# Raw value projections with the root applied to their transposes, and a reordered queue of early loads

### What does this kernel compute?

```python
def rmsnorm(x, g):
    y = x * rsqrt(mean(x * x, -1) + EPS)
    return y * g

def mixer(u, S0, pool_prev, ...):              # u = rmsnorm(x, norm_mix)
    q, k, v, g, p, ga, gb = split(u @ w_in)    # widths 512, 512, 1024, 1024, 512, 1024, 1024
    q, k = rotary(q), rotary(k) * RET_DK ** -0.5
    o, S_new = retention(q, k, v, S0)          # chunks of 128 rows, 4 heads
    o = groupnorm(o) * ret_gn
    ya = (silu(g) * o) @ w_ret_branch
    yb = (pool_mix(p) @ pool_w * pool_scale) @ w_pool_branch
    return (sigmoid(ga) * ya + sigmoid(gb) * yb) @ w_out, S_new, pool_new

h = x + mixer(rmsnorm(x, norm_mix), ...)
y = rmsnorm(h + moe(rmsnorm(h, norm_ffn), ...), norm_final)
# moe: top 4 of 32 experts; h = x @ w_gate_up[e] (1024 x 2048); clamped SwiGLU; @ w_down[e] (1024 x 1024)
```

### What does the change do?

Value tiles (n below K0 = 8) are projected from `x_raw`: the turned rows times the norm weights only, without the reciprocal root. `x_raw` lies in a part of the ring that is free until the experts' first chunk. VectorE multiplies by the root of each row when it copies the turned values to `v_tok` and `v_few`. ScalarE writes `x_raw` straight from PSUM, VectorE keeps `x_kept` and later makes `u_T` from `x_raw` and the roots. The sums of squares come from batch statistics on VectorE for all three row tiles, in place of two Square passes on ScalarE. The roots are spread by TensorE after tile 0 (`turn_roots`), with the turned parameters behind them. The norm weights have a transpose of their own. The first chunk of `w_in` comes in two halves. The constants are asked for behind chunk 3, and the states after chunk 3 has landed.

```diff
+        x_raw = ring[:, 0:KD * NA].rearrange("p (k t) -> p k t", k=KD)
@@ SyncE
+                    if i == 0:
+                        sp.dma_start(dst[:, 0:KD // 2], src[:, 0:KD // 2]).then_inc(first_half_in, 16)
+                        dst, src = dst[:, KD // 2:], src[:, KD // 2:]
...
-                if i == 1:
+                if i == MIX_SLOTS - 1:
                     sp.dma_start(mix_consts[:, :], ins["consts"][:, N_KEPT:]).then_inc(consts_in, 16)
                     sp.dma_start(consts[:, EARLY:], ins["consts"][:, EARLY:N_KEPT]).then_inc(consts_in, 16)
@@ GpSimd, ahead of the four states
+            pool.wait_ge(wmix_in[MIX_SLOTS - 1], 16)
@@ TensorE
+            few = NS + NM
+            for t in range(2):
+                pe.wait_ge(x_in[t], 16)
                 for k in range(KD):
+                    last = pe.transpose(psum[:, 4 + k // 2, (2 * (k % 2) + t) * P:(2 * (k % 2) + t + 1) * P],
+                                        tok[:, t, k * P:(k + 1) * P], ident)
...
+                if t == 0:
+                    pe.wait_ge(norm_in, 16)
+                    pe.transpose(psum[:, 2, 0:KD], rows[0:KD, 0:P], ident[0:KD, 0:KD]).then_inc(norm_turned, 1)
+            pe.wait_ge(x_in[2], 32)
+            for k in range(KD):
+                last = pe.transpose(psum[:, 3, k * few:(k + 1) * few], tok[0:few, 2, k * P:(k + 1) * P],
+                                    ident[0:few, 0:few])
+            last.then_inc(few_turned, 1)
+            def turn_roots():
+                pe.wait_ge(kept, 5)
+                pe.wait_ge(rstd_ready, 1)
+                for t, n in enumerate((P, P, few)):
+                    last = mm(psum[:, 3, t * P:t * P + n], rstd[0:n, t:t + 1].broadcast_to([n, P]), ident[0:n, 0:n],
+                              start=True, stop=True)
+                last.then_inc(rstd_turned, 1)
+                pe.wait_ge(rows_in, 3 * 16)
+                pe.transpose(psum[:, 3, 384:384 + 28], rows[0:28, 0:P], ident[0:28, 0:28]).then_inc(params_turned, 1)
...
-                    x, nk = u_T, KD
+                    x, nk = x_raw if n < K0 else u_T, KD
...
+                    pe.wait_ge(first_half_in, 16)       # n == 0
+                    pe.wait_ge(few_scaled, 1)
+                if n == K0:
+                    pe.wait_ge(u_ready, KD)
                 for k in range(nk):
                     if n == 0:
-                        pe.wait_ge(u_ready, k + 1)
+                        if k == KD // 2:
+                            pe.wait_ge(wmix_in[0], 16)
+                        pe.wait_ge(raw_scaled, k + 1)
                     last = mm(o[:, 0:width], w[:, k, cols:cols + P], x[:, k, 0:width], start=k == 0, stop=k == nk - 1)
...
                 last.then_inc(tile_done, 1)
+                if n == 0:
+                    turn_roots()
@@ ScalarE
-            for t in range(2):
-                act_e.wait_ge(x_in[t], 16)
-                A(squares, tok[:, t], ACT.Square, accum_out=sumsq[:, t:t + 1]).then_inc(sq_done, 1)
...
+            act_e.wait_ge(norm_ready, 1)
+            for k in range(KD):
+                act_e.wait_ge(x_turned, k // 2 * 2 + 2)
+                A(x_raw[:, k, 0:NPR], psum[:, 4 + k // 2, (k % 2) * NPR:(k % 2 + 1) * NPR], ACT.Copy,
+                  scale=norm_mix[:, k:k + 1]).then_inc(raw_scaled, 1)
+            act_e.wait_ge(sq_done, 1)
+            A(rms, sumsq[:, 0:3], ACT.Sqrt, bias=const("eps")[:, 0:1]).then_inc(rms_done, 1)
@@ VectorE, copies of turned values
-                    V.tensor_copy(v_tok[:, :, c], ps[:, 0:2 * P].rearrange("p (t c) -> p t c", t=2))
+                    V.tensor_tensor(v_tok[:, :, c], ps[:, 0:2 * P].rearrange("p (t c) -> p t c", t=2),
+                                    rstd[:, 0:2].rearrange("p (t c) -> p t c", c=1).broadcast_to([P, 2, P]), ALU.mult)
@@ VectorE, at the start
+            for t in range(2):
+                dve.wait_ge(x_in[t], 16)
+                for n in range(2):
+                    step(V.bn_stats(row_stats[:, t, n], tok[:, t, n * 512:(n + 1) * 512]))
+                if t == 0:
+                    dve.wait_ge(norm_turned, 1)
+                    V.tensor_copy(norm_mix, psum[:, 2, 0:KD]).then_inc(norm_ready, 1)
...
+            V.tensor_tensor(x_raw[:, :, NPR:NA], psum[:, 3, 0:KD * few].rearrange("p (k c) -> p k c", k=KD),
+                            norm_mix.rearrange("p (k c) -> p k c", c=1).broadcast_to([P, KD, few]),
+                            ALU.mult).then_inc(few_scaled, 1)
             for n in range(2):
+                step(V.bn_stats(row_stats[:, 2, n], tok[:, 2, n * 512:(n + 1) * 512]))
+            for t in range(3):
+                step(V.bn_aggr(row_moments[:, t], row_stats[:, t].rearrange("p n s -> p (n s)")))
...
+            V.tensor_copy(x_kept[:, :, NPR:NA], psum[:, 3, 0:KD * few].rearrange("p (k c) -> p k c", k=KD)).then_inc(
+                kept, 1)
+            for k in range(0, KD, 2):
+                dve.wait_ge(raw_scaled, k + 2)
+                V.tensor_copy(x_kept[:, k:k + 2, 0:NPR], psum[:, 4 + k // 2].rearrange("p (k c) -> p k c", k=2)).then_inc(
+                    kept, 1)
             dve.wait_ge(rms_done, 1)
             V.reciprocal(rstd, rms).then_inc(rstd_ready, 1)
...
+                V.tensor_tensor(u_T[:, k], x_raw[:, k], psum[:, 3, 0:NA], ALU.mult).then_inc(u_ready, 1)
```

More of the change, by code:

```diff
@@ L235, in unit @@
             return ring[:, u * UNIT:(u + 1) * UNIT]
+        x_raw = ring[:, 0:KD * NA].rearrange("p (k t) -> p k t", k=KD)
+        assert KD * NA <= SLOT
         early = [4 * UNIT]
@@ L315, in build @@
         win = win_all.rearrange("p (s t) -> p s t", s=2)
-        rstd_row = win_all[:, 0:NA]
         pooled = msb("pooled", PG * NT).rearrange("p (g t) -> p g t", g=PG)
@@ L329, in build @@
         logit_parts = msb("logit_parts", NT)
-        squares = qk[:, D:2 * D]
+        first_stats = msb("first_stats", 36 + 6)
+        row_stats = first_stats[:, 0:36].rearrange("p (t n s) -> p t n s", t=3, n=2)
+        row_moments = first_stats[:, 36:42].rearrange("p (t s) -> p t s", t=3)
         squares_last, squares_sum = (sc[:, a:a + 3 * P] for a in (0, 3 * P))
@@ L378, in build @@
         stored, y_out = sem("stored"), sem("y_out")
-        cleared, sq_done, rms_done, rstd_ready, rstd_turned, rstd_row_ready = (
-            sem(n) for n in ("cleared", "sq_done", "rms_done", "rstd_ready", "rstd_turned", "rstd_row_ready"))
+        cleared, sq_done, rms_done, rstd_ready, rstd_turned = (
+            sem(n) for n in ("cleared", "sq_done", "rms_done", "rstd_ready", "rstd_turned"))
         params_turned, params_ready, x_turned, u_ready, kept = (
             sem(n) for n in ("params_turned", "params_ready", "x_turned", "u_ready", "kept"))
+        norm_in, norm_turned, norm_ready, few_turned, raw_scaled, few_scaled, first_half_in = (
+            sem(n) for n in ("norm_in", "norm_turned", "norm_ready", "few_turned", "raw_scaled", "few_scaled",
+                             "first_half_in"))
         tile_done, act_took, dve_took = sem("tile_done"), sem("act_took"), sem("dve_took")
@@ L391, in build @@
             sem(n) for n in ("y_squared", "y_turned", "xn_ready", "router_ready", "totals_done"))
-        squares_summed, sq_few = sem("squares_summed"), sem("sq_few")
+        squares_summed = sem("squares_summed")
         parts_done, parts_took = sem("parts_done"), sem("parts_took")
@@ L526, in _ @@
                 mix_chunk(i)
-                if i == 1:
+                if i == MIX_SLOTS - 1:
                     sp.dma_start(mix_consts[:, :], ins["consts"][:, N_KEPT:]).then_inc(consts_in, 16)
                     sp.dma_start(consts[:, EARLY:], ins["consts"][:, EARLY:N_KEPT]).then_inc(consts_in, 16)
+                if i == MIX_SLOTS + 3:
+                    sp.wait_ge(u_ready, KD)
                 if i in (MIX_SLOTS + 3, MIX_SLOTS + 5):
@@ L798, in _ @@
             pe.wait_ge(ident_in, 16)
-            for t in range(3):
-                pe.wait_ge(x_in[t], 32 if t == 2 else 16)
+            few = NS + NM
+            for t in range(2):
+                pe.wait_ge(x_in[t], 16)
                 for k in range(KD):
-                    last = pe.transpose(psum[:, k, t * P:(t + 1) * P], tok[:, t, k * P:(k + 1) * P], ident)
-                    if t == 2:
+                    last = pe.transpose(psum[:, 4 + k // 2, (2 * (k % 2) + t) * P:(2 * (k % 2) + t + 1) * P],
+                                        tok[:, t, k * P:(k + 1) * P], ident)
+                    if t == 1:
                         last.then_inc(x_turned, 1)
[L806 to L814, removed]
+                if t == 0:
[15 more added lines that the diff above has]
+                pe.transpose(psum[:, 3, 384:384 + 28], rows[0:28, 0:P], ident[0:28, 0:28]).then_inc(params_turned, 1)
             for n in range(T_END):
@@ L848, in _ @@
                         pe.wait_ge(dve_took, T_OUT - T_YB)
[L849 to L854, removed]
+                if n > 0:
```

(66 more changed lines are left out.)

### What does the profiler show before the change?

The page is one execution under the profiler, slowest core; times in us unless marked ns, Lnnn a source line. Parts: engine busy times, 40 slices in busy tenths (PEclk is TensorE's granted clock), DMA queues, the critical chain, the costliest instruction groups (busy, mean ns, idle before and its releaser), DMA issues.

```text
span 1228.2 us, 14689 instructions
## 1 busy us (share of the span) xinstructions
PE 1184.3 (96%) x5910; PEld 624.1 (51%) x5910; DVE 291.6 (24%) x663; ACT 144.8 (12%) x288; POOL 46.3 (4%) x82
## 2 busy tenths in 40 slices
PE   8999999999999999999989999999998999999996
PEld 6888678877443444444434434343443444444432
DVE  2233311223122122121213221223121222212212
ACT  2122111002101101000101010010100000000112
POOL 3023310000000000000000000000000000000000
PEclk9999999999999999999989999999998999999999
DMA  9752776474999999999999999999999999999995
GB/s 313 243 206 80 250 251 225 138 274 154 414 384 418 429 428 427 429 429 429 427 429 429 429 429 429 428 428 427 427 429 427 431 428 429 429 427 430 427 419 207
DMA packets 65886, 450.85 MB, mean 367 GB/s; under 512 B 4433, under 2 KB 35453, under 8 KB 40752
## 3 DMA queue, kind: packets, MB, share of 16 engines
q1 hardware_dynamic: 62416, 438.95, 86.6%
q0 software_dynamic: 3088, 10.77, 2.7%
q10 hardware_dynamic: 344, 0.61, 0.1%
HBM read 444.46 MB, written 6.08 MB: 367 GB/s over the span
## 4 chain that ended last, share of the span: by engine, by line
PE 70%; DMA 27%; DVE 1%; SPq 1%; issue 0%; ACT 0%; POOL 0%; DVEq 0%; POOLq 0%
DMA ring<-in_w_down 26%; PE psum L923 20%; PE psum L934 18%; PE psum L858 18%; PE psum L1006 5%; PE psum L994 2%; DMA ring<-in_w_in 2%; PE psum L1035 1%; PE psum L1036 1%; PE psum L741 0%; PE psum L1023 0%; PE psum L756 0%; PE psum L879 0%; PE psum L924 0%; DVE normed L1782 0%
## 5 line engine op out<-in xcount | busy, mean ns | idle before, releaser
L923 PE MATMUL psum<-ring,x_T 128*64 128x512 f32 x768 | 350.1, 599 | 0.6 <-DVE x_T L1612 0.3
L924 PE MATMUL psum<-ring,x_T 128*64 128x512 f32 x768 | 350.1, 599 | 0.0
L934 PE MATMUL psum<-ring,act_T 128*64 128x512 f32 x736 | 176.5, 634 | 24.7 <-DMA ring<-in_w_down 24.7
L923 PEld LDWEIGHTS psum<-ring,x_T 128*64 128x64 f32 x768 | 99.5, 137 | 190.8 <-issue 180.3
L858 PE MATMUL psum<-u_T,ring 128*128 128x264 f32 (+1 forms) x704 | 167.7, 393 | 2.0 <-DVE u_T L1492 1.2
L858 PEld LDWEIGHTS psum<-u_T,ring 128*128 128x128 f32 x704 | 131.0, 190 | 30.0 <-issue 4.8
L1705 DVE TENSOR_TENSOR hg<-psum,params 128x512 f32<-128x512 f32 x32 | 22.1, 691 | 436.7 <-PE psum L994 436.7
L934 PEld LDWEIGHTS psum<-ring,act_T 128*64 128x64 f32 x736 | 57.7, 145 | 126.5 <-issue 123.4
L1006 PEld LDWEIGHTS psum<-one_hot,normed 128*128 128x128 f32 x816 | 101.0, 196 | 39.2 <-issue 38.3
L923 PE MATMUL psum<-late_ring,x_T 128*64 128x512 f32 x256 | 118.2, 600 | 0.0
L924 PE MATMUL psum<-late_ring,x_T 128*64 128x512 f32 x256 | 118.2, 600 | 0.0
(11 more groups left out here) (265 smaller groups left out, 811.7 us busy)
## 6 DMA issues: line engine op xcount, KB each, us to landing
ring<-in_w_gate_up SPq DMA_DIRECT2D x96, 2048.0 KB, 27.3
ring<-in_w_down SPq DMA_DIRECT2D x42, 2048.0 KB, 31.1
late_ring<-in_w_gate_up SPq DMA_DIRECT2D x32, 2048.0 KB, 28.5
late_ring<-in_w_down SPq DMA_DIRECT2D x14, 2048.0 KB, 31.6
ring<-in_w_in SPq DMA_DIRECT2D x22, 1024.0 KB, 5.7
ring<-in_w_down SPq DMA_DIRECT2D x12, 1024.0 KB, 28.2
ring<-in_state_ret POOLq DMA_DIRECT2D x8, 512.0 KB, 7.4
out<-ring POOLq DMA_DIRECT2D x8, 512.0 KB, 4.5
```

What stands on the lines that cost most here:

```text
L923: mm(psum[0:CAP, 2 * j + n], x, gate, start=first, stop=final)
L924: last = mm(psum[CAP:P, 2 * j + n], x, up, start=first, stop=final)
L934: last = mm(psum[j * CAP:(j + 1) * CAP, 4 + n], hidden[:, j, 4 * h + i], w, start=h == 0 and i == 0, stop=h == 1 and i == 3)
```

### What were the times without the change?

| | |
|---|---|
| median of three executions | 1229.53 us |
| span of the profiled execution | 1228.2 us |
| PE busy | 1184.3 us (96%) |
| DVE busy | 291.6 us (24%) |
| ACT busy | 144.8 us (12%) |
| HBM read over the span | 444.46 MB |
| chain that ended last, by engine | PE 70%, DMA 27%, DVE 1% |

### Did it help?

The kernel needs nearly the same time, 0.22% less.

The changed kernel took 1226.11 us in the median of six executions (1225.39 to 1228.78), the kernel before 1230.07 us (1227.49 to 1230.77). The ratio is 0.9978, with a 95% interval of 0.9968 to 0.9988. In a second set the changed kernel took 1225.98 us against 1228.72, ratio 0.9982 (0.9973 to 0.9991). The medians lie 4.0 and 2.7 us apart; the text goes by the ratios, which have an interval. By them the change saves 2.2 to 2.7 us, and between 1.1 and 3.9 by the two intervals. The forecast was a gain of 1.1 us, to 1228.4.

A forecast was written before the change was run, and what follows sets the result against it. TensorE bounds the mixer, loads setting the end only at the fifth tile; second tile at 16.0 plus 12.3 us puts the fifth at 28.3, not 29.42, so 1.1 us sooner: 1228.4 us, range 1226.2 to 1230.2.

The forecast's parts named there:

- The value path: Start of the mixer: first matmul at 9.4 us, roots at about 14.9, second value tile near 16.0 against 16.3 before.
- this head start: First value tile, no longer waiting for roots: starts some 2.9 us sooner, most of it turning into a wait after it.
- the small steps: VectorE's queue ahead of the roots, from few_scaled at about 9.4 us: about 1.1 us of small steps.
- The danger that it named: Kept copies, sharing PSUM with ScalarE, run late: roots at 17.5 us, fifth tile at 30.9, kernel 1231.0; slower given 0.09.
- The chunk: Fifth value tile: 0.79 us of waiting for chunk 2, behind the constants and sharing engines with the states; reordering attacks this.
- The term that was too small: Fifth value tile's start: 16.0 + 12.3 = 28.3 us rather than 29.42, 1.1 us sooner.
- Carried to the end: From fifth tile to kernel end: the ring is full when the experts start, so the whole 1.1 us should arrive.

### Why the forecast had the right cause and too small a gain

**The main cause.** The change lets the fifth value tile start 1.5 to 3.0 us sooner, and the rest of the mixer follows it. That tile starts at the later of two times: the landing of its chunk of `w_in`, which stood behind 1 MB of constants in SyncE's queue, and the end of the tile before it, which stood behind the roots. With the reordered loads alone the kernel gained 0.7 us (ratio 0.9994, 0.9985 to 1.0003, an interval that holds no gain as well). With the raw projections alone it gained nothing (1.0006, 0.9997 to 1.0014): TensorE waited 1.87 us for the chunk, and the fifth tile started at 29.39 us against 29.42. With both it started at 27.06 and 27.96 us in two traces, and the kernel took 0.9978 and 0.9982 of the time before, 2.2 to 2.7 us less.

**The value path.** The forecast put the first tile at 9.4 us in place of 12.30 (it was 9.79 and 8.89) and said that most of this head start would become a wait for the roots, behind VectorE's copies of the turned rows to `x_kept`. That held: the wait is 0.74 us, the spreading of the roots takes another 1.01, and with the reciprocal moved ahead of the copies the wait was gone and the next tile started 4.78 us after the first in place of 5.76. The size was a little off. The roots were forecast for 14.9 us and came at 14.40 in the first trace, since the small steps took about 0.7 us in all, 0.35 of it the three aggregations, and not 1.1. So the second tile started at 15.55 us and not at 16.0; in the second trace, where the first tile came 0.90 us sooner, it started at 14.65. The danger that it named, copies slowed to roots at 17.5 us because ScalarE reads PSUM at the same time, did not arise: ScalarE had scaled its last part by 10.87 us, the first copy started at 11.84, and the four took 2.47 us, against about 2.6 forecast.

**The chunk.** The forecast said that the chunk is late because it stands behind the constants and shares the transfer engines with the states. Moving the constants was enough: with the states asked for at 11.61 us, as before, and the constants behind the fourth chunk, the fifth tile started at 27.38 us without waiting. What the states alone had cost the chunk was not measured. The Trainium skill, page "DMA: Bandwidth & Descriptors", section "Issuing engines are not separate DMA queues", says that transfers started by several engines run on the same 16 and interleave. The traces agree: with the states asked for that early, the 800 KB of constants took 21.6 us from issue to landing, against 12.5 with the states held. But the fifth tile's chunk was in time with the sharing as without it.

**The term that was too small.** The forecast took the fifth tile at 29.42 us before, from one trace, and at 28.3 after, 1.1 us of gain. The 12.3 us that it took from the second tile to the fifth held (12.41 in both traces of the changed kernel); too late was the second tile's start, and the start before the change was taken as fixed. Both ends move from one execution to the next:

- After, the tile came at 27.06, 27.38 and 27.96 us (the middle one with the states asked for as early as before). It now follows the loading of the rows of `x` and their turning by TensorE, and the first eight turns took 1.10 us in one trace of the changed kernel and 1.97 us in the other. Before, the wait for the roots and the scaled rows hid this: the first tile started at 12.30 us with slow first turns (417 ns each) and at 12.31 with fast ones (272). With the raw projections alone the chunk's landing hid it: the first eight turns took 1.93 us, and the fifth tile came at 29.39.
- Before, the tile came at 29.42 us in one trace and at 30.04 in another, where the granted clock fell to 0.60 over the 4 us from the first tile's start, and two tiles took 9.35 us in place of 7.79. At the fifth tile that costs only 0.62 us, as it waited for its chunk in the first trace. The same fall (0.61, 9.32 us) is in the trace of the loads alone. Both kernels leave TensorE partly idle ahead of the first tile: it was busy 4.95 and 4.07 us of the 7.30 ahead of it in the two traces of before (the second has the fall), 4.01 of 7.20 with the loads alone (with the fall), and 4.23 of 4.80 and 2.98 of 3.90 in the two traces of the changed kernel. None of the five traces with raw projections has the fall. Two windows of the changed kernel's first trace, ahead of its first tile and over it (us, busy PE, PEld, DVE, ACT and POOL, then granted clock, DMA share, GB/s):

```profile
5.00:9.80 4.80, 4.23 (x27) 3.63 (x26) 2.88 (x7) 1.96 (x6) 0.00 (x0) 1.00 1.06 330
9.80:13.80 4.00, 4.00 (x16) 2.91 (x16) 3.90 (x12) 1.36 (x4) 1.26 (x2) 1.00 1.10 348
```

So the gain at the fifth tile lies between 1.46 us (29.42 less 27.96) and 2.98 us (30.04 less 27.06), which holds the gain by both ratios (2.2 and 2.7 us), though not the 4.0 us between the first two medians. How often the clock falls there before the change was not counted: two of the three traces of kernels without raw projections have it. That the idle time causes it is argued from these traces, not shown by an experiment. The Trainium skill, page "TensorE: Matmul & The Clock Gate", Part 1, says that the throttled state is the default, that activity releases it, and that the first slow matmuls of one kernel vary in number from run to run. The number of slow turns does vary here, with 1.97 against 1.10 us for the same eight (417 against 273 ns for one). But the granted clock reads 1.00 from 5 to 7 us in both traces, so no row here shows that the slow turns are that state.

**Carried to the end.** The forecast said that the whole gain should reach the end. The profiled pair agrees: 1.46 us at the fifth tile, 1.55 at the experts' start, 2.4 at the end. But the step is looser than it was put. Between the fifth tile and the experts the eight traces show two lengths, 262.6 and 263.7 to 263.8 us. The longer one has a fall of the clock near 287 us: 0.57 from 284 to 288 us in the first trace of the changed kernel, 1.00 in its second. The experts' stage took 933.7 to 935.4 us. These 1.2 and 1.7 us come and go with kernels of either kind, and are as large as the gain. With the roots moved ahead the experts started 1.25 us sooner than in the second trace of the change, and both spans were 1223.8 us. Where that 1.25 us went, and whether it is lost as a rule, stays open. The windows of the fall near 287 us, with the same columns, first in the first trace of the changed kernel and then in its second:

```profile
284.00:288.00 4.00, 4.00 (x24) 4.00 (x24) 2.58 (x16) 1.38 (x2) 0.00 (x0) 0.57 0.91 373
```

```profile
284.00:288.00 4.00, 3.76 (x30) 3.10 (x29) 3.47 (x17) 3.25 (x4) 0.00 (x0) 1.00 0.98 422
```

### What carries over to other kernels?

Where a step waits for two things that end within a microsecond of each other, shortening either one alone gives little: look for what is second in line (here a chunk behind 1 MB of constants, 1.87 us late once the compute was ready) and move both. Put in a transfer queue first what is wanted first. A start time read from one trace is one draw: where a later wait hid the differences of earlier steps, removing it lets them through, so a small difference at the start wants a second trace of each kernel.

### What was not expected of the hardware?

- The granted clock fell near the first tile, to a mean of 0.60 or 0.61 over 4 us, in two of the three traces without raw projections, behind 7.30 and 7.20 us in which TensorE was busy for 4.07 and 4.01; the first two tiles took 1.5 to 1.6 us longer each time. It fell there in none of the five traces with raw projections. A fall near 287 us is in four of eight traces, whose stretch from the fifth tile to the experts is 1.1 to 1.2 us longer.
- With 2 MB of states asked for by GpSimd at 11.61 us, 800 KB of constants in SyncE's queue landed 21.6 us after their issue in place of 12.5, and the chunks ahead of them in that queue were still in time.
- With raw projections, three batch aggregations took 0.35 us together and a copy of 512 float32 columns from PSUM 0.62 us (2.47 for four).
